# The prompt's merge products moved behind the sample's output tiles, with merge, routing and experts in one block

### Which function is being tuned?

```python
def encoder_layer(x, c, ...):
    sh1, sc1, ga1, sh2, sc2, ga2 = jnp.split((jax.nn.silu(c) @ w_ada + b_ada)[:, None, :], 6, axis=-1)
    h = rms_norm(x, g_pre1) * (1.0 + sc1) + sh1
    qr, kr, vr, gr, qh, ih, ffh, fbh, gh, za, zb = split_cols(h @ w_in)
    y_ret = retention_mixer(qr, kr, vr, gr, gn_ret)
    y_hg = hgrn2_mixer(qh, ih, ffh, fbh, gh, lb, gn_hg)
    merged = jax.nn.sigmoid(za) * (y_ret @ w_br_ret) + jax.nn.sigmoid(zb) * (y_hg @ w_br_hg)
    x = x + ga1 * rms_norm(merged @ w_out, g_post1)
    h2 = rms_norm(x, g_pre2) * (1.0 + sc2) + sh2
    return x + ga2 * rms_norm(expert_choice_ffn(h2, w_router, w_gate, w_up, w_down), g_post2)

def expert_choice_ffn(h, w_router, w_gate, w_up, w_down):   # t: the tokens of one group
    cap = 2 * n_tok // 16                       # 128 for the sample, 32 for the prompt
    aff = jax.nn.softmax(t @ w_router, axis=-1)
    gate, idx = lax.top_k(aff.T, cap)           # each of 16 experts chooses its tokens
    xe = t[idx]
    a, u = einsum('ecd,edf->ecf', xe, w_gate), einsum('ecd,edf->ecf', xe, w_up)
    ye = einsum('ecf,efd->ecd', jax.nn.silu(a) * u, w_down) * gate[..., None]
    return jnp.zeros_like(t).at[idx.reshape(-1)].add(ye.reshape(-1, d))
```

### What does the change do?

Merge, routing and experts become one function and one block, so no barrier of all engines stands between them. The merge's units are those of the sample alone, 16 of them, and the splitting of the output weights stands among them on ScalarE and VectorE. The prompt's part of the merge is eight units of its own (both branches into one bank, 24 products of 256 columns a unit), which load their branch weights again and stand on TensorE after the sample's eight output tiles; both prompt output tiles follow, beside VectorE's rounds for the sample. The last prompt tile is scaled by VectorE ahead of the columns of the sample's indices. The prompt's selection comes after the sample's first expert rows, its gather and its transposes between and after the first expert products, and GpSimd makes the low parts of weight pieces 2 and 3. The buffers are placed by hand (`place`), and the adaLN weights have one buffer instead of two, reloaded from ScalarE's queue. The definitions of `gate_up`, `down`, `turn_x` and the other expert functions are moved as they were, but for waits by name.

```diff
+def place(nc, at, *specs):
+
+    with ExitStack() as s:
+        if at > 0:
+            s.enter_context(nc.sbuf_tensor(f"gap_{specs[0][0]}", [P, int(256 * at)], F32))
+        return [s.enter_context(nc.sbuf_tensor(n, shape, kind)) for n, shape, kind in specs]
...
+def phase_tail(nc, t):
...
+                if tl == 4:
+                    sp.wait_ge(s["mhigh"], NS_T)
+                    sp.wait_ge(s["mlow"], NS_T)
+                    for m in range(2):
+                        sp.dma_start(yp_raw[:, m], t.yT_dram[m].rearrange("h p n -> p h n")[:, :, NSAMPLE:NTOK]).then_inc(s["yp"], 16)
+                    for n in range(2):
+                        load_prompt_weights(n)
+                    for n in range(2):
+                        load_prompt_sig(n)
+                    sp.wait_ge(s["m"], PER)
+                    for n in range(2, NWP):
+                        load_prompt_weights(n)
+            load_prompt_weights(4)
+            load_prompt_sig(2)
+            store_tile(NS_T - 1)
+            load_prompt_weights(5)
+            load_prompt_sig(3)
+            store_normed(NS_T - 1)
+            load_prompt_weights(6)
+            load_prompt_sig(4)
+            load_prompt_weights(7)
+            for n in range(5, KC):
+                load_prompt_sig(n)
+            for tl in range(NS_T, NT):
+                load_rows(tl)
+            for j in range(4):
+                load_piece(sp, t, j)
+            sp.wait_ge(s["ph"], 2)
+            sp.wait_ge(s["pl"], 2)
...
+            for tl in range(NS_T - 1):
+                residual(tl)
+            prompt_weights_low(2)
+            prompt_weights_low(3)
+            residual(NS_T - 1)
+            prompt_merge(0)
+            prompt_weights_low(4)
+            prompt_merge(1)
+            prompt_merge(2)
+            prompt_weights_low(5)
+            prompt_merge(3)
+            prompt_weights_low(6)
+            prompt_merge(4)
+            prompt_weights_low(7)
+            for n in range(5, KC):
+                prompt_merge(n)
+            pool.wait_ge(s["ph"], 2)
+            pool.tensor_tensor(m_low[:, :, 4:KC], mergedP[:, 4:KC].rearrange("p c (x n) -> p x c n", x=2), m_high[:, :, 4:KC],
+                               ALU.subtract)
+            pool.drain()
+            pool.sem_inc(s["pl"], 1)
...
+            for k in range(2):
+                pool.wait_ge(s_nd[k], 16 * len(range(k, NS_T, 2)))
+            pool.wait_ge(s["o"], NT)
+            pool.wait_ge(s["idxs"], 1)
+            gather(rows_s, t.idx_s, 0, s_rows_first, t.xn_dram[0:NSAMPLE])
+            pool.wait_ge(s["scaled"], NT)
+            pool.wait_ge(s_x[(NT - 1) % 3], 16 * ((NT - 1) // 3 + 1))
+            pool.tensor_tensor(x1[:, (NT - 1) % 3], x1[:, (NT - 1) % 3], x[:, (NT - 1) % 3], ALU.add).then_inc(s["x1"], 1)
+            for k in range(3):
+                pool.wait_ge(s_x1d[k], 16 * len(range(k, NT, 3)))
+            piece_low(2)
             for k in range(2):
                 pool.wait_ge(s_nd[k], 16 * len(range(k, NT, 2)))
-            pool.wait_ge(s["o"], NT)
...
+            def prompt_merge(n):
+                if n in (0, 1):
+                    pe.wait_ge(s["wplowd"], n + 1)
+                else:
+                    pe.wait_ge(s["wplowp"], n - 1)
+                if n == 0:
+                    pe.wait_ge(s["yplow"], 1)
+                    pe.wait_ge(s["scaled"], NS_T - 1)
+                if n >= 2:
+                    pe.wait_ge(s["pp"], n - 1)
+                for z in range(2):
+                    for c in range(HEADS):
+                        mm = split_products(pe, bank[n % 2][:, z * NPROMPT:(z + 1) * NPROMPT], wp_high[n % NWP][:, z, c],
+                                            wp_low[n % NWP][:, z, c], yp_high[:, 1 - z, c], yp_low[:, 1 - z, c],
+                                            c == 0, c == HEADS - 1)
+                mm.then_inc(s["pm"], 1)
+
+            for u in range(NU):
+                merge(u)
+            pe.wait_ge(s_next, 32)
+            pe.wait_ge(s_wolow, KC)
...
-            out(NS_T)
+            prompt_merge(0)
             turn(NS_T - 2)
             route(NS_T - 3)
+            prompt_merge(1)
+            prompt_merge(2)
+            route(NS_T - 2)
             turn(NS_T - 1)
-            free(NS_T + 1)
-            out_half(NS_T + 1, 0)
-            route(NS_T - 2)
+            prompt_merge(3)
             route(NS_T - 1)
-            out_half(NS_T + 1, 1).then_inc(s["o"], 1)
+            prompt_merge(4)
+            prompt_merge(5)
             pe.wait_ge(s["aff"], 1)
             pe.wait_ge(s["mc"], 1)
             for k in range(QT):
                 mm = pe.transpose(ps_aff[0:2 * NE, k * P:(k + 1) * P], lg_s[:, k].rearrange("p h e -> p (h e)"), t.ident[:])
             mm.then_inc(s["at"], 1)
-            turn(NS_T)
-            route(NS_T)
-            turn(NS_T + 1)
-            route(NS_T + 1)
-            pe.wait_ge(s["affp"], 1)
-            for k in range(2):
-                mm = pe.transpose(ps_ip[0:NE, k * P:(k + 1) * P], lg_p[:, k], t.ident[:])
-            mm.then_inc(s["atp"], 1)
+            prompt_merge(6)
+            prompt_merge(7)
+            pe.wait_ge(s["scaled"], NS_T)
+            for h in range(2):
+                pe.wait_ge(s["ph"], h + 1)
+                pe.wait_ge(s["pl"], h + 1)
+                for hf in range(2):
+                    mm = out_part(NS_T, hf, 4 * h, 4 * h + 4)
+            mm.then_inc(s["o"], 1)
+            pe.wait_ge(s["pp"], KC)
+            out_part(NS_T + 1, 0)
+            out_part(NS_T + 1, 1).then_inc(s["o"], 1)
             pe.wait_ge(s["f"], 1)
             pe.transpose(ps_is[:, 0:2 * NE], best_s[:], t.ident[0:2 * NE, 0:2 * NE])
...
+            turn_x(0, 0)
+            route(NS_T + 1)
+            turn_x(0, 1)
+            pe.wait_ge(s["affp"], 1)
+            for k in range(2):
+                mm = pe.transpose(ps_ip[0:NE, k * P:(k + 1) * P], lg_p[:, k], t.ident[:])
+            mm.then_inc(s["atp"], 1)
+            gate_up(0, 0)
+            gate_up(0, 1)
             pe.wait_ge(s["fp"], 1)
             pe.transpose(ps_ip[0:CP, 256:256 + NE], best_p[:], t.ident[0:NE, 0:NE])
             pe.transpose(ps_ip[0:CP, 256 + NE:256 + 2 * NE], foundf_p[:], t.ident[0:NE, 0:NE]).then_inc(s["itp"], 1)
+            gate_up(0, 2)
             pe.wait_ge(s["icolsp"], 1)
             for k in range(2):
                 mm = pe.matmul(ps_ip[:, 384 + k * NE:384 + (k + 1) * NE], four_ident[:], cols_p[:, k], start=True, stop=True)
             mm.then_inc(s["ibp"], 1)
+            gate_up(0, 3)
+            turn_x(0, 2)
...
+            branch_high(1)
+            for n in range(2, KC):
+                out_weights_high(n - 2)
+                branch_high(n)
+            out_weights_high(KC - 2)
...
+                    act.wait_ge(s["yp"], 32)
+                    act.activation(yp_high[:], yp_raw[:], ACT.Copy).then_inc(s["yphigh"], 1)
+                    for n in range(NWP):
+                        prompt_weights_high(n)
             norm(NS_T - 1)
+            prompt_weights_high(4)
+            modulate(NS_T - 2)
+            modulate(NS_T - 1)
+            prompt_weights_high(5)
+            act.wait_ge(s["sm"], 1)
+            act.activation(lg_s[:], lg_s[:], ACT.Exp).then_inc(s["exp"], 1)
+            prompt_weights_high(6)
+            prompt_high(0)
+            prompt_weights_high(7)
+            prompt_high(1)
             act.drain()
             squares(NS_T)
...
+            for n in range(1, KC):
+                parts(2 * n)
+                if n + 1 < KC:
+                    out_weights_low(n - 1)
+                    branch_low(n + 1)
+                if n == KC - 1:
+                    out_weights_low(KC - 2)
+                    out_weights_low(KC - 1)
+                    low(0)
+                parts(2 * n + 1)
             low(1)
...
+            prompt_parts(4)
+            dve.wait_ge(s["ph"], 1)
+            dve.tensor_tensor(m_low[:, :, 0:4], mergedP[:, 0:4].rearrange("p c (x n) -> p x c n", x=2), m_high[:, :, 0:4],
+                              ALU.subtract).then_inc(s["pl"], 1)
+            prompt_parts(5)
             dve.wait_ge(s["at"], 1)
             dve.tensor_copy(aff_s[:], ps_aff[0:2 * NE, 0:HALF])
             dve.drain()
             for r in range(ROUNDS):
                 chosen(aff_s, best_s, found_s, r)
-                if r == 0:
-                    variance(0, NS_T + 1)
-                if r == 6:
-                    variance(1, NS_T + 1)
+                if r == 1:
+                    prompt_parts(6)
+                if r == 2:
+                    prompt_parts(7)
                 if r == 9:
-                    dve.wait_ge(s["l"], NT)
-                    centre(lg_p[:], ps_l[:, NS_T * NE:NT * NE].rearrange("p (k e) -> p k e", e=NE), mx_p, 2, s["smp"])
-                if r == 10:
+            variance(0, NS_T + 1)
+            scaled(NS_T + 1)
...
+            piece_low(0)
+            piece_low(1)
```

(244 more changed lines are left out.)

823 lines of the change are left out of this document (367 added, 456 removed).

### Where does the old version spend its time?

The page is one execution under the profiler, slowest core; times in us unless marked ns, Lnnn a source line. Parts: engine busy times, 40 slices in busy tenths (PEclk is TensorE's granted clock), DMA queues, the critical chain, the costliest instruction groups (busy, mean ns, idle before and its releaser), DMA issues. The chain is left out here.

```text
span 2841.4 us, 48334 instructions
## 1 busy us (share of the span) xinstructions
PE 2655.7 (93%) x20554; PEld 2139.2 (75%) x20554; DVE 1770.3 (62%) x2140; ACT 1338.3 (47%) x1424; POOL 301.7 (11%) x246
## 2 busy tenths in 40 slices
PE   5999999999999998984999999999999999999993
PEld 2798888888888787873777777777777777777772
DVE  4575766757500053547777777777777777767775
ACT  5444535445211111453555555555555565555552
POOL 2010010101000021220011101110111101110110
PEclk8999999999999999996999999999999999999996
DMA  9211011111142165462888878888888888888886
GB/s 354 74 31 52 24 34 49 31 52 30 49 153 94 68 205 187 135 230 65 295 292 299 284 279 290 291 291 291 297 291 299 283 286 286 290 298 286 285 289 231
DMA packets 285510, 564.79 MB, mean 199 GB/s; under 512 B 24480, under 2 KB 90864, under 8 KB 285040
## 3 DMA queue, kind: packets, MB, share of 16 engines
q1 hardware_dynamic: 273216, 540.60, 53.9%
q0 software_dynamic: 7680, 20.98, 3.2%
q10 hardware_dynamic: 4400, 0.13, 0.1%
HBM read 514.44 MB, written 47.20 MB: 198 GB/s over the span
## 5 line engine op out<-in xcount | busy, mean ns | idle before, releaser
L2315 DVE TENSOR_TENSOR we_low<-ring,we_high 128x2048 fp32r<-128x2048 f32 x384 | 877.9, 2291 | 368.5 <-ACT we_high L2264 368.5
L2264 ACT ACTIVATE we_high<-ring 128x2048 fp32r<-128x2048 f32 x384 | 734.2, 1913 | 443.8 <-PE ps_ey L2236 279.8
L1335 PE MATMUL ps_a<-h_high,w_high 128*128 128x512 f32 (+1 forms) x696 | 252.7, 363 | 5.3 <-ACT pair L855 5.3
L1337 PE MATMUL ps_a<-h_high,w_low 128*128 128x512 f32 (+1 forms) x696 | 247.2, 355 | 0.0
L1336 PE MATMUL ps_a<-h_low,w_high 128*128 128x512 f32 (+1 forms) x696 | 247.2, 355 | 0.0
L2203 PE MATMUL ps_ep<-ring,xp 128*32 128x256 f32 x4096 | 234.3, 380 | 0.0
L2234 PE MATMUL ps_ey<-we_high,hidT_high 128*128 128x512 f32 x512 | 206.6, 403 | 0.0
L2178 PE MATMUL ps_eg<-we_high,xs_high 128*128 128x512 f32 x512 | 206.0, 402 | 0.3 <-DVE xs_low L2339 0.3
L2203 PEld LDWEIGHTS ps_ep<-ring,xp 128*32 128x32 f32 x4096 | 126.5, 110 | 99.5 <-issue 22.5
L2180 PE MATMUL ps_eu<-we_high,xs_high 128*128 128x512 f32 x512 | 200.2, 391 | 0.0
L2183 PE MATMUL ps_eu<-we_high,xs_low 128*128 128x512 f32 x512 | 200.2, 391 | 0.0
(11 more groups left out here) (324 smaller groups left out, 4975.1 us busy)
## 6 DMA issues: line engine op xcount, KB each, us to landing
ring<-in_w_gate SPq DMA_DIRECT2D x256, 512.0 KB, 10.2
ring<-in_w_up SPq DMA_DIRECT2D x256, 512.0 KB, 11.3
ring<-in_w_down SPq DMA_DIRECT2D x256, 512.0 KB, 5.8
w_raw<-in_w_in SPq DMA_DIRECT2D x52, 512.0 KB, 4.1
w_ring<-in_w_ada SPq DMA_DIRECT2D x20, 1024.0 KB, 8.8
sig_dram<-sig SPq DMA_DIRECT2D x15, 640.0 KB, 5.5
sig_g<-sig_dram SPq DMA_DIRECT2D x16, 512.0 KB, 4.0
yT_dram<-pair SPq DMA_DIRECT2D x8, 640.0 KB, 5.5
```

Source lines behind the costliest of these rows:

```text
L1335: pe.matmul(out, w_high, x_high, start=start, stop=False)
L1337: return pe.matmul(out, w_low, x_high, start=False, stop=stop)
L2264: act.activation(w_high[:, s % SPLIT], t.ring[:, s % RAW], ACT.Copy).then_inc(s_high, 1)
L2315: dve.tensor_tensor(w_low[:, s % SPLIT], t.ring[:, s % RAW], w_high[:, s % SPLIT], ALU.subtract).then_inc(s_low, 1)
```

### How fast was the old version?

| | |
|---|---|
| median of 3 executions | 2843.82 us (2843.31 to 2843.89) |
| the profiled execution | 2843.36 us, span 2841.4 us |
| TensorE busy | 2655.7 us (93%), mean granted clock 0.971 |
| VectorE busy | 1770.3 us (62%) |
| ScalarE busy | 1338.3 us (47%) |
| GpSimd busy | 301.7 us (11%) |
| moved by DMA | 564.79 MB, 199 GB/s on average |

### What was predicted before the run?

TensorE bounds nearly the whole kernel, VectorE's selection the stretch between merge and experts. Copy 41 us earlier - 3.5 (selection) + 1 (first expert product) - 6.5 (first prompt product) = 32 us, so 2812 us; 8 in 10 between 2801 and 2825.

### Did it help?

Change in run time: -0.62%.

The changed kernel takes 2826.64 us (2825.66 to 2827.59) against 2843.86 us before: a ratio of 0.9938, 95% interval 0.9921 to 0.9955, or 17.2 us less. Forecast were 2812 us, 32 us less, and the time lies above the range.

What follows compares the result with a forecast made beforehand.

Steps and rivals of the forecast that it cites:

- What bounds the stretch: Between merge and experts: VectorE's selection of the sample's tokens is the limit, not TensorE, which works only 6.13 us from 1280 to 1300.
- Handover from merge to output projection, 15 us: Output weights split inside the merge: the copy comes 15 us earlier, from 11.7 us of idle time and the slow clock.
- The copy of the affinities earlier by 41 us: Start of the selection: 21 us (prompt merge) + 15 (handover) + 5 (six of eight prompt merge units ahead) = 41 us earlier.
- The first expert product about 20 us behind the indices: After the selection: about 20 us instead of 21; barrier and prompt's selection go, last prompt tile's residual, norm and transposes come in.
- its way to the slower side: Extra splits hold the last sample tile, prompt parts the selection, one adaLN buffer the tiles: 45 us, 2857 us; slower 0.02.
- Selection 48 us long: From copy to indices: 48 us instead of 44.6, as it now carries prompt parts, variances and the last tile's scaling.
- First prompt product 20 us behind the first expert product: Start of the experts: the late prompt gather makes this gap about 20 us instead of 13.5.

### Why was the prediction right in direction and nearly twice too large?

The change brings 17.2 us, from 2843.86 to 2826.64 us, where 32 were forecast. The gain comes from the sample's selection on VectorE, which holds up the first expert products and starts 32.4 us earlier. The largest single cause is that the splitting of the output weights is hidden in the merge: with it put back behind the merge the kernel took 2839.60 us, so it is worth 13.0 of the 17.2 us. The main cause of the shortfall of 14.8 us is that GpSimd, which now shares the splitting, holds VectorE's operations just where TensorE waits for them, and that TensorE's clock falls to half behind the idle time. Putting off one pair of GpSimd's subtractions made the kernel 6.8 us faster; giving another two back to VectorE made it 2.4 us faster.

- **What bounds the stretch: right.** VectorE's selection was said to be the limit there, and the work ahead of it what counts. With two of the eight prompt merge units moved from beside the selection to ahead of it, total work unchanged, the copy of the affinities (the start of the selection) came 5.1 us later, the indices 3.4 us, and the kernel took 3.6 us more.

- **Handover from merge to output projection, 15 us: right in mechanism, near in size.** With the splitting of the output weights put back behind the merge, TensorE waits 11.8 us there (0.8 in the changed kernel), the copy comes 13.3 us later, and the kernel takes 2839.60 us, 13.0 us more. Without the hidden splitting, the moved prompt merge and the single block together are worth about 4 us, and no run separates the two: they bring the copy 19.1 us earlier than in the kernel before, and most of that is lost again behind it by the terms below.

- **The copy of the affinities earlier by 41 us: the first term that failed, measured 32.4.** The prediction let the new splits of the prompt run beside the last sample tile at no cost. VectorE's three splits and GpSimd's two stand in the chain of that tile. VectorE's two of 128x1024 took 2.27 us each and the variance behind them 2.34 us; with GpSimd's pair merely put behind the residual they took 1.17 and 0.16 us. The delay left TensorE idle for 4.74 us, and for the next 13.6 us it was granted clock 0.59 on average, so mostly the lower level of 1.2 GHz. With the GpSimd pair put behind, the wait was 1.67 us, the clock 1.00, the copy 7.4 us earlier and the kernel at 2819.83 us, 6.8 us less. That is most of the 8.6 us that this term is short; of the rest no run shows the cause, though the handover's 13.3 us instead of 15 would cover it. The prediction had named these splits only as its way to the slower side.

- **The first expert product about 20 us behind the indices: the second that failed, measured 28.2.** The dependences were read rightly: the last prompt tile's residual, norm and transposes do fill about 20 us. Missing was GpSimd's splitting of weight pieces 2 and 3, 4.50 us each. Two VectorE operations that prepare the first expert rows began just behind those and took 4.85 and 4.66 us instead of 0.69. With both pieces split by VectorE, the two operations took 0.69 us and the product came 20.05 us behind the indices. The kernel then took 2824.26 us, 2.4 us less only, and the experts' second block began 2.1 us earlier. VectorE has the 4.5 us itself, TensorE waits 3.65 us for the prompt's selection, and its clock is 0.69 in the 9.4 us after that. So the cause of the 8.2 us (28.2 instead of 20) is shown, but this way of curing it gives back only 2.4 of them.

- **The trace of the kernel before already had the sign of it.** This is the view by tile of the subtraction that makes the low part of a tile's merged values, in the kernel before (shortest, median and longest in ns, first and last start):

```profile
...
L1906 DVE TENSOR_TENSOR m_low<-mergedT,m_high x10: 1216/3466/3469, 1114.8 to 1233.3; 128x1024 fp32r<-128x1024 f32 x10
...
```

  And this is one of them in the timeline, with the GpSimd operation beside it, and one that had none:

```profile
...
1141.49 3.47 DVE L1906 TENSOR_TENSOR m_low<-mergedT,m_high 128x1024 fp32r<-128x1024 f32 x1
...
1141.49 2.40 POOL L1709 TENSOR_TENSOR yT<-yT 128x1024 f32<-128x1024 f32 x1 [26.14 <-DVEq L1930]
...
1219.73 1.23 DVE L1906 TENSOR_TENSOR m_low<-mergedT,m_high 128x1024 fp32r<-128x1024 f32 x1
...
```

  Seven of the ten took 3.47 us, and each of those began within 0.01 us of a GpSimd residual of 2.4 us; the other three took 1.22 or 1.23 us, one of them beside GpSimd memsets. The three steps of the selection, each of which goes through the one buffer of affinities, keep their 0.66 to 0.68 us while GpSimd multiplies and adds. The page "SBUF — State Buffer" of the Trainium skill, section "Who interferes with whom", states this as a rule: a VectorE instruction with two SBUF inputs contends with a GpSimd instruction that reads SBUF, not with one that only writes it; issue order decides which of the two waits; and a VectorE instruction with at most one SBUF input, outside the two-port performance modes, does not contend. The trace agrees: the operations that stretched have two inputs in SBUF and began behind GpSimd's, by 4.0 to 4.2 us under a 4.50 us subtraction, and the selection's steps and the subtraction beside the memsets kept their times.

- **Selection 48 us long: too much.** It is 44.4 us from copy to indices, against 44.6 before, so where 3.5 us were taken off, 0.2 us came in: 3.7 us to the good. As the traces read, the prompt's parts, variances and the scaling of the last tile stand where waits and the prompt's own steps stood before; no run tests that.

- **First prompt product 20 us behind the first expert product: right, 19.5.** But TensorE now waits 5.0 us ahead of the prompt products, and the clock behind that wait is 0.62: the 64 took 5.77 us instead of 3.66, the last 2.1 us of the account. The next 64, with no wait ahead of them, took 3.66 us again.

- **The sum.** 32 - 8.6 (copy) + 3.7 (selection) - 8.2 (first expert product) + 0.4 - 2.1 (prompt products at the low clock) = 17.2 us. Behind it nothing is lost: the experts' second block begins 17.3 us earlier (1328.44 against 1345.70 us), and the span is 17.1 us shorter. Runs show the cause of 7.4 of the 8.6 us and of the 8.2 us; the other terms are read from the two traces alone. In kernel time those two runs brought 6.8 and 2.4 us of the 14.8 us that are missing; whether the two add up, no run shows.

### What carries over to other kernels?

When work is shared out to GpSimd, look at what VectorE does in those microseconds: an operation with two inputs in SBUF can be held until GpSimd's ends, and the profile books that as VectorE's busy time, not as a wait. So look for one shape with two durations (shortest against median in the view by tile) ahead of any estimate. Where one engine's serial work holds up a phase, count what stands ahead of it on the busy engine, and count a new gap of some microseconds together with the half-clock stretch that may stand behind it.

### What did the runs show of the hardware?

- A gap of 4.74 us on TensorE was followed by 13.6 us at a granted clock of 0.59, though TensorE was busy in all of them; a gap of 1.67 us at the same place left it at 1.00. The shorter gap saved 3.1 us, and the stretch from there to the selection took 22.3 instead of 27.3 us, 5.0 us that go with the clock. The granted clock was 0.50 for the first 10.2 of the 13.6 us. The page "TensorE: Matmul & The Clock Gate" of the Trainium skill, section "Part 1: The HAM clock gate", has these as the clock's two states, 1.2 GHz after idleness and 2.4 GHz under sustained work. The two levels and the fall behind the gap agree; that the lower level lasted through 10.2 us of unbroken work is this trace's own figure, and its cause is not shown.
- A tiny operation is stretched like a large one: VectorE's addition over 128x1 values took 2.34 us instead of 0.16 while GpSimd subtracted.
- The GpSimd side can pay as well: its pair over 128x1024 values took 6.11 us beside VectorE's splits and 4.70 us beside VectorE's other work.
